# Far probabilities kept twice and turned by one transpose, conditioning strips one place later in a weight stream

**Profile.** The page is one execution under the profiler, slowest core; times in us unless marked ns, Lnnn a source line. Parts: engine busy times, 40 slices in busy tenths (PEclk is TensorE's granted clock), DMA queues, the critical chain, the costliest instruction groups (busy, mean ns, idle before and its releaser), DMA issues.

```text
span 344.8 us, 9442 instructions; the slowest of 8 cores (335.9 to 344.8 us)
## 1 busy us (share of the span) xinstructions
PE 317.2 (92%) x4198; PEld 256.5 (74%) x4198; DVE 141.5 (41%) x324; ACT 98.4 (29%) x252; POOL 4.4 (1%) x11
## 2 busy tenths in 40 slices
PE   0767897999999999999999999999999899999993
PEld 0202387999988999998888987777789588867781
DVE  0391244035456585245166514454420533334243
ACT  1801182133223234222033122222230421212123
POOL 3100000000000000000000000000000000000000
PEclk9999998999999999999999976999999899999998
DMA  7999999999999999999997960399999999999960
GB/s 183 323 337 305 358 325 324 346 329 337 343 350 333 354 336 327 336 348 335 327 350 277 310 240 0 116 315 321 331 342 339 348 351 342 342 347 325 319 274 30
DMA packets 15089, 104.93 MB, mean 304 GB/s; under 512 B 1669, under 2 KB 1993, under 8 KB 2633
## 3 DMA queue, kind: packets, MB, share of 16 engines
q1 hardware_dynamic: 14904, 104.25, 89.7%
q10 hardware_dynamic: 146, 0.09, 0.1%
HBM read 104.08 MB, written 0.26 MB: 303 GB/s over the span
## 4 chain that ended last, share of the span: by engine, by line
PE 81%; DMA 15%; SPq 1%; DVE 1%; issue 1%; ACT 1%; DVEq 0%
PE bank L598 13%; DMA ring<-in_q 8%; PE bank L551 7%; PE bank L539 7%; DMA ring<-in_ada 7%; PE bank L891 6%; PE bank L725 6%; PE bank L879 6%; PE bank L916 6%; PE bank L756 6%; PE bank L569 5%; PE bank L740 3%; PE bank L582 3%; PE bank L826 2%; PE bank L644 1%; PE bank L642 1%
## 5 line engine op out<-in xcount | busy, mean ns | idle before, releaser
L1200 DVE COPY fold<-bank 128x272 f32<-128x272 f32 (+2 forms) x56 | 26.6, 477 | 61.6 <-PE bank L551 31.9
L598 PE MATMUL bank<-hT,ring 128*128 128x200 f32 x256 | 47.0, 335 | 0.0
L598 PEld LDWEIGHTS bank<-hT,ring 128*128 128x128 f32 x256 | 42.7, 188 | 0.5
L991 ACT ACTIVATE fold<-bank 128x272 f32<-128x272 f32 (+2 forms) x56 | 24.7, 441 | 56.2 <-PE bank L725 21.6
L1151 DVE SCALAR_TENSOR_TENSOR acc<-ring,cond,acc 128x1024 f32<-128x1024 f32 x28 | 35.8, 1280 | 0.8
L551 PE MATMUL bank<-q_diag,ring 128*128 128x136 f32 x256 | 32.8, 283 | 0.0
L539 PE MATMUL bank<-hq,ring 128*64 128x68 f32 x768 | 29.0, 232 | 2.7 <-DMA ring<-in_q 2.3
L551 PEld LDWEIGHTS bank<-q_diag,ring 128*128 128x128 f32 x256 | 30.4, 190 | 0.8
L539 PEld LDWEIGHTS bank<-hq,ring 128*64 128x64 f32 x768 | 26.0, 143 | 6.2 <-DMA ring<-in_q 2.7
L756 PEld LDWEIGHTS bank<-fold,ring 128*64 128x64 f32 x512 | 17.3, 136 | 6.9 <-issue 5.0
L523 PE MATMUL bank<-ring,cond 128*1 128x512 f32 x64 | 16.6, 591 | 6.2 <-DMA ring<-in_ada 6.1
(11 more groups left out here) (143 smaller groups left out, 387.2 us busy)
## 6 DMA issues: line engine op xcount, KB each, us to landing
ring<-in_ada SPq DMA_DIRECT2D x23, 1024.0 KB, 23.3
ring<-in_q SPq DMA_DIRECT2D x12, 1024.0 KB, 27.1
ring<-in_k SPq DMA_DIRECT2D x12, 1024.0 KB, 27.9
ring<-in_v SPq DMA_DIRECT2D x12, 1024.0 KB, 20.0
ring<-in_down SPq DMA_DIRECT2D x9, 1024.0 KB, 19.6
ring<-in_linear SPq DMA_DIRECT2D x7, 1024.0 KB, 20.3
ring<-in_gated SPq DMA_DIRECT2D x7, 1024.0 KB, 19.1
late<-in_linear SPq DMA_DIRECT2D x4, 1024.0 KB, 18.4
```

The lines of the kernel that those rows point to most:

```text
L598: last = nc.tensor.matmul(bank, strips(name)[:, p % 2, P * k:P * (k + 1)], hW[:, k], start=k == 0, stop=k == KT - 1)
L991: nc.scalar.activation(dst, src(bank), ACT.Copy).then_inc(wide_read[1], 1)
L1200: nc.vector.tensor_copy(dst, src(bank)).then_inc(wide_read[0], 1)
```

**Starting point.**

| what | value |
|---|---|
| time, two runs | 341.95 and 367.1 us, median 354.52 |
| profiled execution | 346.56 us; span of its slowest core 344.8 us (cores 335.9 to 344.8) |
| granted clock of the cores | 0.971 (the slowest) to 0.998 |
| busy: PE, PEld, DVE, ACT | 92%, 74%, 41%, 29% of the span |
| DMA | 104.93 MB, mean 304 GB/s |
| moved in the last seven of 40 slices | 342 342 347 325 319 274 30 GB/s |
| chain that ended last | PE 81%, DMA 15% |
| longest waits of PE | for the norm's squares 10.4 us, for conditioning strips 6.1 us in five |
| chain at the end | the last two `down` chunks on PE from 335.21 us, 3.51 us |

**Task.**

```python
DSW_PATTERNS = ((128, 1), (512, 4), (2048, 16))

def dilated_mixture_attention(h, w_in, w_out):
    B, S, _ = h.shape
    qkv = (h @ w_in).reshape(B, S, 3, DSW_GROUPS, DSW_HEADS, DSW_HEAD_DIM)
    outs, lses = [], []
    for g, (window, dilation) in enumerate(DSW_PATTERNS):
        o, lse = dilated_window_attention(qkv[:, :, 0, g], qkv[:, :, 1, g], qkv[:, :, 2, g], window, dilation)
        outs.append(o)
        lses.append(lse)
    weights = jax.nn.softmax(jnp.stack(lses, axis=0), axis=0)
    o = jnp.sum(weights[..., None] * jnp.stack(outs, axis=0), axis=0)
    return o.reshape(B, S, D_MODEL).astype(h.dtype) @ w_out

def reference(...):
    cond = jax.nn.silu(c)
    mod = cond @ w_ada[i] + b_ada[i]
    sh1, sc1, g1, sh2, sc2, g2 = jnp.split(mod, 6, axis=-1)
    h = modulate(x, norm_mix[i], sh1, sc1)
    x = x + g1[:, None, :] * dilated_mixture_attention(h, attn_w_in[j], attn_w_out[j])
    h = modulate(x, norm_ffn[i], sh2, sc2)
    x = x + g2[:, None, :] * conv_ffn(h, ffn_w_up[i], ffn_conv_w[i], ffn_conv_b[i], ffn_w_down[i])
    return rms_norm(x, norm_final)
```

**Patch.**

`probs` gets 64 more columns. VectorE writes the weighed far probabilities there first, then weighs the whole row in place; so the far part stands twice, side by side, as 128 columns. TensorE turns these with one transpose, where two matmuls with the identity wrote the two halves of the bank. In the stream, each of the 16 conditioning strips moves to the next marked place: the mark behind weight 3 is dropped, one behind weight 29 is new. VectorE adds the last strip in the seventh and eighth step of the weighed h.

```diff
+NS_TWICE = NS + JP
-ADA_BEHIND = (3, 5, 7, 9, 11, 12, 13, 15, 17, 19, 21, 23, 25, 26, 27, 28)
+ADA_BEHIND = (5, 7, 9, 11, 12, 13, 15, 17, 19, 21, 23, 25, 26, 27, 28, 29)
...
-        probs = tensor("probs", [NQ, BH, NS], scope=scope)
+        probs = tensor("probs", [NQ, BH, NS_TWICE], scope=scope)
...
-                    for t, keys in enumerate((slice(0, P), slice(WT, WT + P), slice(S_MID, S_FAR))):
-                        nc.tensor.transpose(bank[:, NQ * t:NQ * (t + 1)], probs[:, h, keys], ident[0:NQ, 0:NQ])
-                    for at in halves:
-                        last = nc.tensor.matmul(bank[at, NQ * 3:NQ * 4], probs[:, h, S_FAR:NS], ident[0:NQ, 0:NQ],
-                                                start=True, stop=True)
+                    for t, keys in enumerate((slice(0, P), slice(WT, WT + P), slice(S_MID, S_FAR), slice(S_FAR, NS_TWICE))):
+                        last = nc.tensor.transpose(bank[:, NQ * t:NQ * (t + 1)], probs[:, h, keys], ident[0:NQ, 0:NQ])
...
                 for h in heads:
-                    nc.vector.tensor_scalar(probs[:, h], probs[:, h], den[:, b, h:h + 1], None, ALU.mult
+                    nc.vector.tensor_scalar(probs[:, h, NS:NS_TWICE], probs[:, h, S_FAR:NS], den[:, b, h:h + 1], None, ALU.mult
+                                            ).then_inc(far_weighed, 1)
+                for h in heads:
+                    dve.wait_ge(far_weighed, BH * b + h + 1)
+                    nc.vector.tensor_scalar(probs[:, h, 0:NS], probs[:, h, 0:NS], den[:, b, h:h + 1], None, ALU.mult
                                             ).then_inc(weighed, 1)
...
                 take_weighed_h(k)
                 if k < BP:
                     ada_behind(("v0", BP // 2 + k // 2), k % 2)
-                elif k < BP + 2:
-                    ada_behind(("v12", 0), k % 2)
+                else:
+                    ada_behind(("v12", (k - BP) // 2), k % 2)
```

More of the change, by code:

```diff
@@ L310, in decoder_layer @@
         top_done, exp_done, den_done, weighed = sem("top_done"), sem("exp_done"), sem("den_done"), sem("weighed")
+        far_weighed = sem("far_weighed")
         last_got, final_full, x1_turned, rows_taken, folded_done = (
@@ L1012, in exponentials @@
                     act.wait_ge(top_done, BH * b + h + 1)
-                    nc.scalar.activation(probs[:, h], probs[:, h], ACT.Exp, bias=less_top[:, b, h:h + 1],
+                    nc.scalar.activation(probs[:, h, 0:NS], probs[:, h, 0:NS], ACT.Exp, bias=less_top[:, b, h:h + 1],
                                          scale=SCORE_SCALE, accum_out=den[:, b, h:h + 1]).then_inc(exp_done, 1)
@@ L1210, in mask_scores @@
                 dve.wait_ge(head_full, u + 1)
-                nc.vector.tensor_tensor_reduce(probs[:, h], head[u % 2][0:NQ, 0:NS], mask[:], 1.0, MASKED, ALU.add, ALU.max,
+                nc.vector.tensor_tensor_reduce(probs[:, h, 0:NS], head[u % 2][0:NQ, 0:NS], mask[:], 1.0, MASKED, ALU.add, ALU.max,
                                                top[:, b, h:h + 1]).then_inc(head_read, 1)
```

**Outcome.** Slower: a run takes 4.4% more time than it did.

| | executions | median us | range us |
|---|---|---|---|
| kernel before, chip of the prediction | 10 | 366.08 | 341.95 to 368.93 |
| whole change, same chip | 11 | 359.11 | 357.92 to 374.98 |
| kernel before, second chip, run beside the next row | 7 | 351.79 | 346.93 to 377.6 |
| whole change, second chip | 4 | 340.19 | 339.54 to 344.42 |

The ratio on record is 1.0444 (95% interval 1.0341 to 1.0546), which reads as slower, and the 359.11 us lie outside the range of the prediction. That ratio can't be understood without one fact: it sets the two shortest executions of the kernel before (341.95 and 344.55 us; its other eight took 365.65 to 368.93 us) beside executions of the change that all have cores at a lowered TensorE clock. So whether the change makes the kernel slower is left unclear by it.

The account below looks back on a forecast made before the run. The prediction took the kernel to be bound by the TensorE stream (PE 81% of the chain of waits). Its terms, -2.3 - 2.2 + 0.1 + 1 = -3.4 us from 341.95, gave 338.6 us; range 334 to 346.

Parts of the forecast that it names:

- The turns: Transposes of each head's probabilities: one more transpose replaces two half matmuls, saving 0.14 us per head, 2.2 us for 16.
- VectorE's added operations: 16 small VectorE operations; the last sum of section 4 waits for an accumulation, perhaps 0.1 us lost.
- The early q strip: Third pattern's first q strip moves from ring place 14 to 13, needing no free place; about 2.3 us go.
- The megabyte behind the pause: A wo strip, about 3.1 us, falls behind the queue's pause; about 1 us returns as waits for last strips.
- margin of some 3 us: At the stream's end: PE takes the last strip some 3 us after the queue's end at about 334 us.
- The second pause: Last conditioning strip freed later may pause the queue 0 to 2 us; at 4 or more, end near 345 us.

Follow-up runs that it names:

- stream alone: Kernel before with only the conditioning strips moved one place later, old turns kept; full-clock cores median 339.8 us, executions 346.73 to 349.34 us.
- turns alone: Whole change with the conditioning strips put back as in the kernel before; median 352.09 us, full-clock cores 334.8 us.
- first strip only: New turns with the old stream, except the first conditioning strip moved from behind weight 3 to behind weight 6; median 340.81 us, full-clock cores 335.1 us.

**Why the prediction was wrong, and where its mechanism held.**

**The miss: every core was reckoned at full clock.** The prediction started from 341.95 us, which it took for an execution without a lowered core, and had no term for the clock, though the other of its two times was 367.1 us. All executions of the change on that chip had at least one pair of cores whose granted clock fell; in the profiled one it fell from 1.00 to 0.81 at about 172 us and was not back at 1.00 until about 332 us. Those cores span 353.8 to 355.7 us, the others of the same execution 334.6 to 336.9. That is the main cause of the 359.11 us and of the ratio 1.0444. The same instructions on undisturbed cores of the same execution take some 20 us less.

**The change is not the cause of the fall as far as the runs show.** On a second chip the unchanged kernel had 43 of 104 pairs of cores with a mean clock under 0.967, the changed one 6 of 40, and the changed one took less time: 340.19 against 351.79 us, and in an earlier series 343.94 against 351.68. Why fewer pairs fell with the change stays open. On the chip of the prediction the unchanged kernel took 365.65 to 368.93 us in eight of ten executions, where the change took 357.92 to 359.30 in ten of eleven: 2% less. Its clocks in those ten are not recorded, so that it fell in the eight and not in the two is likely but not shown: where clocks are recorded, the kernel before took 346.56 and 346.93 us without a fallen pair and 349.84 us or more with one. Why the fall starts at 172 us on one chip and between 270 and 282 us on the other stays open.

**The turns won more than reckoned.** The prediction let the two half matmuls become one more transpose at the old price, 0.14 us a head, 2.2 us in all. Measured, two heads went from 1.26 to 0.55 us, 0.35 us a head. It is not only the two halves that go: the three transposes that stay also speed up, from 0.13 to 0.07 us each, now that no ordinary matmul stands between them (whether that is the reason, no run separates). In the last six heads TensorE waited 0.35 us for each copy out of the banks, two heads took 1.02 us, and less is won. Between two undisturbed cores the stretch from the first middle scores to the first near values shrank from 141.0 to 135.9 us, of which 1.1 us was a wait for a q strip; the turns account for about 4 us. With the new turns and the stream left as it was, cores with a mean clock of 0.99 or more were 3.4 us faster (334.8 against 338.2). The 0.1 us reckoned for VectorE's added operations no run separates.

**The early q strip held, though the wait was two waits.** The prediction took one conditioning strip out ahead of the third pattern's first q strip and let its whole wait go, 2.3 us on the slowest core. On an undisturbed core (core 4) it was 1.17 us for the third pattern's strip and 1.11 us for the near pattern's; moving all sixteen conditioning strips removes both. With only the first conditioning strip moved, behind weight 6, the second wait grew to as much as 3.5 us.

**The megabyte behind the pause held, and cost more.** With one weight strip more to bring after the queue's pause, the prediction gave 1 us for waits on the last strips. Undisturbed cores had 2.7 to 3.9 us of waits for FFN strips. The term was too small: its margin of some 3 us was read on the slowest core, while four of the eight cores of the kernel before already waited 0.2 to 1.3 us for such strips and so had none. Three runs carry the cause. With the stream moved and the old turns such waits came to 2.6 to 4.6 us on six of eight cores, and cores outside fallen pairs gained nothing (340.3 against 340.0 us). With only the first conditioning strip moved they fell to a mean of 0.6 us, and a core that began the FFN 3.1 us later came to its last down matmul 2.9 us earlier. With the new turns and the old stream, three cores that began the FFN at 263.8 to 264.4 us started their last down matmul at 325.0 to 328.2 us; with the whole change, three that began at 263.6 us did so at 330.1 to 330.8. So it isn't TensorE's being early that makes the waits. The second pause, feared as the way to a slower end, did not open on undisturbed cores. On core 2 of the profiled execution on the first chip it did (84 GB/s in one slice of 8.9 us), and cost nothing, since PE at 0.81 waited for no FFN strip.

So on cores with a mean clock of 0.99 or more the sum is about -6 us up to the output projection, +4 us behind it, and -2.0 us measured (336.2 against 338.2 us). That figure leaves out the cores of the old kernel with a short dip of the clock, told below; over all cores outside fallen pairs it is -3.7 us (336.2 against 340.0) and, in the later series, -3.0 us (336.8 against 339.8). That this is near the -3.4 us forecast is luck: the turns gave more, the last strips took more, and the dip had no term. On cores at 0.93 to 0.97 it is -7.1 us (341.6 against 348.7 us): in the profiled ones TensorE waited for no FFN strip, so the lead of some 7 us that they had at the near values was kept.

**What to carry to other kernels.**

Before a time is compared, look at each core's granted clock: on eight cores busy with matmuls the slowest core's clock can be worth 20 us where the change is worth 2 to 7. Moving strips to later places in a stream frees their places in the ring later, and so can put another transfer behind the queue's pause; if the queue then never rests until the end, each megabyte can be paid for there by every core whose TensorE is fast enough to wait. One more transpose can cost less than the matmul trick that avoids it: measure the whole group of transposes and not the one that is swapped. And when cores are sorted by their clock, see that the limit does not sort out what the change itself mends.

**What the hardware did that was not expected.**

**The clock between the two levels.** 0.81 for 60 to 160 us in the profiled executions, on pairs of cores, with PE busy nearly throughout; seen with the change and without it.

**A half-level dip that goes with the old turns.** Core 5 of the kernel before, in stretches:

```profile
196.00:200.00 4.00, 4.00 (x36) 1.00 1.00 285
200.00:203.00 3.00, 2.99 (x40) 0.82 0.99 393
203.00:206.00 3.00, 3.00 (x58) 0.50 0.32 134
...
209.00:212.00 3.00, 3.00 (x8) 0.50 0.00 0
```

From the last turns of the second batch on, the clock stands at 0.50 (1.2 GHz) for about 10 us, though PE counts as busy. In the profiled executions, 8 of 24 cores with the old turns had a mean clock under 0.7 in a 5 us stretch between 200 and 210 us (before twice, and the stream alone); of 40 cores with the new turns (whole change three times, turns alone, first strip only) none had. The dip costs that core some 4 us (near values to output projection: 54.2 us on core 5, 49.7 on core 4) and makes it the slowest of the eight. It fits with this that executions gained more than cores at 0.99 or more did: 346.56 and 346.93 us before without a fallen pair (and perhaps 341.95 and 344.55, whose clocks are not recorded), 339.54 to 340.53 us with the change. The prediction had no term for this either. It goes with the turns and not with the stream: three of eight cores dipped with the stream alone, none with the turns alone.

The same page of the Trainium skill, Part 4, says that the full clock doesn't engage for the transpose mode. A whole series of transposes stood ahead of the near values in the change as well, and no profiled core dipped to 0.50 there; what in the old mixture lets the clock go was not tried.
